# Sample-token attention of two linear-attention branches, four heads packed in 16 rows

## The diff under test

The sample rows of all four heads are put together as 16 rows (head, token). POOL copies the sample columns of k, v and o of each branch into a packed tile of 16 columns; then there is one transpose for all heads, one score product of 16x16 whose entries between different heads are masked to zero, and one intra product. The product with the incoming state takes the queries of each head in a 16-column tile that is zero in the other heads' columns, and adds the four products up in PSUM. The stabilisers are spread to the 16 rows by two more products in a new gate step (g6), with a further DVE part (g7). Norms and gates of the sample act on 16 rows at once, and there is one transpose back. The prompt's part is as before.

```diff
-                attn_q.extend([..., [("g4",)], [], [("g5",)], [], [("turn", "q")]])
+                attn_q.extend([..., [("g4",)], [], [("g5",)], [("g6",)], [], [("g7",), ("turn", "q")]])
...
-        b = [[]] + [[("at", g, x, i)] for i in (0, 2) for x in ("num", "nums")] + [[]]
+        b = [[]] + [[("at", g, "num", i)] for i in (0, 2)] + [[("at", g, "nums")]] + [[]]
...
             def attend(s):                                   # POOL
+                if s[2] in ("kts", "vts", "ots"):
+                    kind = s[1] + s[2][0]
+                    if kind == "rk":
+                        dve_did(pool, ("turn", "k"))
+                    else:
+                        drained(pool, last_unit(kind))
+                    pool.tensor_copy(heads4(columns[kind][:, :]), mats[kind][:, :, P:N]).then_inc(columns_packed, 1)
+                    return
...
+            def g6(s):                                       # TensorE
+                x_free(s)
+                dve_did(pe, ("g4",))
+                spread = cst[0:TS, C_SPREAD:C_SPREAD + RS]
+                small(xb(s)[0:RS, 0:4], spread, aa[0:TS, 4:8])
+                small(xb(s)[0:RS, 4:16], spread, gs_s[:, :, :].rearrange("p i h -> p (i h)")).then_inc(x_pe, 1)
...
-                    t, n = (slice(P, N), TS) if what[2:] else (slice(0, P), P)
-                    for h in range(HEADS):
-                        mm = pe.transpose(b[0:n, P * h:P * h + P], m[:, h, t], ident)
+                    if what[2:]:
+                        pe.wait_ge(columns_packed, PACKED_AT[g + what[0]])
+                        mm = pe.transpose(b[0:RS, 0:P], columns[g + what[0]][:, :], ident)
+                    else:
+                        for h in range(HEADS):
+                            mm = pe.transpose(b[:, P * h:P * h + P], m[:, h, 0:P], ident)
...
+                    if what == "scs":
+                        mm = small(b[0:RS, 0:RS], columns[g + "k"][:, :], q[:, :, P:N])
...
+                    if few:
+                        small(xb(s, 0)[0:RS, 0:EW], sws[:, :], v1s[:, :])
+                        for h in range(HEADS):
+                            mm = small(xb(s, 1)[0:RS, 0:EW], qs[:, h], s_smp[:, hh + h], h == 0, h == HEADS - 1)
...
                     for i in range(2):
-                        mm = small(b[:, EW * i:EW * i + EW], keys[:, h0 + i], vals[:, h0 + i])
+                        mm = small(b[:, EW * i:EW * i + EW], (kws if few else kw)[:, h0 + i], v1s[:, :] if few else v1[:, h0 + i])
...
-                    for h in range(HEADS):
-                        mm = pe.transpose(two(xb(s, h // 2), N)[:, h % 2, P:N], rt[0:TS, HEADS + h, 0:P], ident[0:TS, 0:TS])
+                    mm = pe.transpose(xb(s, 1)[:, 2 * N:2 * N + RS], rt[0:RS, HEADS, 0:P], ident[0:RS, 0:RS])
...
+            def g6(s):                                       # DVE (ACT then takes Exp of ps)
+                x_ready(dve, s)
+                own_(TT(packed[:, :, :], xb(s)[0:RS, 0:16].rearrange("p (i h) -> p i h", i=4),
+                        cst[0:RS, C_OWN:C_OWN + 4].unsqueeze(1).to_broadcast([RS, 4, HEADS]), ALU.mult))
+                own_.wait()
+                own_(dve.tensor_reduce(ps[:, :], packed[:, :, :], AX.X, ALU.add))
+                part()
+
+            def g7(s):
+                act_did(dve, ("g6",))
+                own_(TS_(kscale_s[:, :], cst[0:RS, C_OWN:C_OWN + 4], ps[:, S_WS:S_WS + 1], KSCALE, ALU.mult, ALU.mult))
+                part()
...
+                if what == "scs":                            # DVE: queries into their zeroed tile
+                    if g == "m":
+                        drained(dve, last_unit("mq"))
+                    spread = qs[:, :, :].rearrange("p g c -> p (g c)")[:, 0:3 * (RS + TS) + TS]
+                    for h in range(HEADS):
+                        c = h * (RS + TS)
+                        own_(dve.tensor_copy(spread[:, c:c + TS], mats[g + "q"][:, h, P:N]))
...
-            groups = ((P, 0, E_FL), (TS, HEADS, E_FLS))
+            groups = ((P, 0, HEADS, ex[:, E_FL:E_FL + HEADS]), (RS, HEADS, HEADS + 1, ps[:, S_FL:S_FL + 1]))
```

More of the change, by code:

```diff
@@ L25 @@
 TS = 4
+RS = HEADS * TS
 N = P + TS
@@ L45 @@
 C_SEL, C_QD, C_KD, C_KDS, C_GD, C_M01, C_NEG, C_GB = 640, 648, 652, 656, 660, 688, 716, 744
-C1 = 752
+C_SPREAD, C_OWN, C_MSKS, C_DKS, C_QDS = 752, 768, 772, 788, 804
+C1 = 805
 V_CW, V_AW, V_CB, V_LG, V_LB, V_RG, V_MG = 0, 31, 34, 35, 36, 37, 38
 NV = 39
-E_PR, E_IN, E_FL, E_WS, E_DC, E_INS, E_FLS, E_WSS, E_DCS = 0, 28, 32, 36, 40, 44, 48, 52, 56
-NE = 60
+E_PR, E_IN, E_FL, E_WS, E_DC, E_DCS = 0, 28, 32, 36, 40, 44
+NE = 48
+S_A, S_IN, S_FL, S_WS = range(4)
 RING, PAIR_SLOTS = 8, 4
@@ L193, in make_plan @@
                     attn_q.extend([[("ift",)], [("g1",)], [], [], [], [("g2",)], [], [("g3",)], [], [("g4",)], [],
-                                   [("g5",)], [], [("turn", "q")]])
+                                   [("g5",)], [("g6",)], [], [("g7",), ("turn", "q")]])
                 continue
@@ L343 @@
 ACT_AT, DVE_AT, X_AT, X_PREV, X_LAST = count_parts()
+PACKED_AT = {}
+for _s in PLAN:
+    if _s[0] == "at" and _s[2] in ("kts", "vts", "ots"):
+        PACKED_AT[_s[1] + _s[2][0]] = len(PACKED_AT) + 1
 UNIT_N = {(kind, i): u + 1 for u, (kind, i, _, _, _) in enumerate(UNITS)}
@@ L436, in hybrid_step @@
         attn_at = spot[0]
-        so = at("so", [P, 2 * HEADS, P], F32, spot[0])
+        so = at("so", [P, HEADS + 1, P], F32, spot[0])
         kw = sb("kw", [P, HEADS, P])
@@ L440, in hybrid_step @@
         sw = sb("sw", [P, HEADS, P])
-        sws = sb("sws", [P, HEADS, TS])
+        sws = sb("sws", [P, RS])
         rt_at = spot[0]
-        rt = sb("rt", [P, 2 * HEADS, EW])
+        rt = sb("rt", [P, HEADS + 1, EW])
         turn = at("turn", [P, HEADS, N], F32, rt_at)
@@ L448, in hybrid_step @@
         v1 = sb("v1", [P, HEADS, EW])
-        v1s = sb("v1s", [P, HEADS, EW])
+        v1s = sb("v1s", [P, EW])
+        qs = sb("qs", [P, HEADS, RS])
+        columns = {x: sb(f"columns_{x}", [P, RS]) for x in ("mk", "mv", "mo", "rk", "rv")}
+        packed = sb("packed", [RS, 4, HEADS])
+        ps = sb("ps", [RS, 4])
+        kscale_s = sb("kscale_s", [RS, HEADS])
+        gs_s = sb("gs_s", [TS, 3, HEADS])
         x_own = at("x_own", [P, KD, TW + 1], F32, attn_at)
@@ L518, in hybrid_step @@
         ready, ones_set, first_half = sem("ready"), sem("ones_set"), sem("first_half")
+        columns_packed = sem("columns_packed")
         scaled_by_pool, scaled_by_dve = sem("scaled_by_pool"), sem("scaled_by_dve")
@@ L949, in attend @@
                         drained(pe, last_unit("mq"))
-                    t, n = (slice(P, N), TS) if what == "scs" else (slice(0, P), P)
-                    for h in range(HEADS):
-                        mm = small(b[0:n, n * h:n * h + n], k[:, h, t], q[:, h, t])
+                    if what == "scs":
+                        mm = small(b[0:RS, 0:RS], columns[g + "k"][:, :], q[:, :, P:N])
+                    else:
+                        for h in range(HEADS):
+                            mm = small(b[:, P * h:P * h + P], k[:, h, 0:P], q[:, h, 0:P])
                 elif what in ("num", "nums"):
                     few = what == "nums"
-                    t, n = (slice(P, N), TS) if few else (slice(0, P), P)
-                    sc, vals, s_in = (sws, v1s, s_smp) if few else (sw, v1, s_prev)
                     act_did(pe, ("at", g, "vts" if few else "vt"))
@@ L959, in attend @@
                     act_did(pe, ("state", LAST_PAIR[g]))
-                    for i in range(2):
[L961 to L969, removed]
-                        mm = small(b[:, EW * i:EW * i + EW], keys[:, h0 + i], vals[:, h0 + i])
+                    if few:
+                        small(xb(s, 0)[0:RS, 0:EW], sws[:, :], v1s[:, :])
+                        for h in range(HEADS):
+                            mm = small(xb(s, 1)[0:RS, 0:EW], qs[:, h], s_smp[:, hh + h], h == 0, h == HEADS - 1)
+                    else:
+                        for i in range(2):
+                            cols = slice(EW * i, EW * i + EW)
+                            small(xb(s, 0)[:, cols], sw[:, h0 + i], v1[:, h0 + i])
+                        for i in range(2):
+                            cols = slice(EW * i, EW * i + EW)
+                            mm = small(xb(s, 1)[:, cols], q[:, h0 + i, 0:P], s_prev[:, hh + h0 + i])
+                elif what in ("upd", "upds"):
+                    few = what == "upds"
+                    act_did(pe, ("at", g, "kts" if few else "kt"))
+                    for i in range(2):
+                        mm = small(b[:, EW * i:EW * i + EW], (kws if few else kw)[:, h0 + i], v1s[:, :] if few else v1[:, h0 + i])
                 else:
@@ L1119, in g4 @@
                 part()
+            def g6(s):
+                dve_did(act, s)
+                own_(act.activation(ps[:, S_IN:S_WS + 1], ps[:, S_IN:S_WS + 1], ACT.Exp))
+                part()
             def w(s):
@@ L1123, in w @@
```

(104 more changed lines are left out.)

12 lines of the change are left out of this document (6 added, 6 removed).

## What the kernel has to compute

```python
def step(carry, inp):
    C, n, m = carry
    qc, kc, vc, ic, fc = inp
    F = cumsum(log_sigmoid(fc)); ig = ic
    logw = where(causal, F[..., :, None] - F[..., None, :] + ig[..., None, :], -inf)
    b = F + m[..., None]
    m_t = maximum(max(logw), b)
    wts, inter = exp(logw - m_t[..., None]), exp(b - m_t)
    s = einsum('blhd,bshd->bhls', qc, kc) * wts
    num = einsum('bhls,bshe->bhle', s, vc) + einsum('blhd,bhde->bhle', qc, C) * inter[..., None]
    den = sum(s) + einsum('blhd,bhd->bhl', qc, n) * inter
    h = num / maximum(abs(den), exp(-m_t))[..., None]
    ...
    C_new = C * dec[..., None, None] + einsum('bhs,bshd,bshe->bhde', ws, kc, vc)
```

## Where the time went without the edit

| | before |
|---|---|
| device time, median of 2 runs | 451.45 us |
| the profiled execution: time, span of its slowest core | 451.12 us, 449.3 us |
| busy PE, DVE, ACT, POOL | 98%, 42%, 28%, 17% |
| granted clock of that core, as a share of full speed | 0.965 |
| spans of the 8 cores | 444.0 to 449.3 us |
| DMA | 72.05 MB, mean 160 GB/s |

### Profiler output for the unedited kernel

One profiled execution on the slowest core, in us unless ns is written; L12 is line 12 of the kernel. 1 busy time (PEld: TensorE's weight loads), 2 busy tenths in 40 slices (PEclk: granted clock), 3 DMA queues, 4 the chain that ended last, 5 costly groups with the idle time before them and its releaser, 6 DMA issues.

```text
span 449.3 us, 9039 instructions; the slowest of 8 cores (444.0 to 449.3 us)
## 1 busy us (share of the span) xinstructions
PE 439.6 (98%) x3681; PEld 433.7 (97%) x3681; DVE 189.3 (42%) x588; ACT 126.7 (28%) x304; POOL 77.1 (17%) x82
## 2 busy tenths in 40 slices
PE   7999999999999999999999999999999999999994
PEld 7999999999999999999999999999999999999993
DVE  4889146325831701515682353368303532010212
ACT  2854043232212311312531241222425120000132
POOL 0499500004040012003001101020010001111410
PEclk9999899999999999999999999999999889898988
DMA  7999322423552353443225223536155898888811
GB/s 221 335 330 283 111 81 95 143 93 111 136 187 95 98 178 101 140 125 128 89 96 178 95 96 108 175 96 81 62 187 188 250 298 264 278 241 269 265 62 48
DMA packets 22784, 72.05 MB, mean 160 GB/s; under 512 B 3768, under 2 KB 5048, under 8 KB 22744
## 3 DMA queue, kind: packets, MB, share of 16 engines
q1 hardware_dynamic: 21976, 69.99, 50.5%
q0 software_dynamic: 480, 1.19, 0.9%
q10 hardware_dynamic: 288, 0.30, 0.2%
HBM read 69.74 MB, written 1.73 MB: 159 GB/s over the span
## 4 chain that ended last, share of the span: by engine, by line
PE 95%; DMA 2%; DVE 2%; ACT 1%; issue 0%; SPq 0%; DVEq 0%; ACTq 0%
PE u_bank L798 51%; PE t_bank L813 12%; PE t_bank L819 12%; PE t_bank L816 12%; PE x_bank L853 7%; DMA x_own<-in_xown 2%; PE x_bank L946 1%; DVE w_sc L1234 1%; PE x_bank L873 1%; DVE yt L1636 0%; ACT w_hi L1021 0%; DVE yr L1633 0%; ACT p_hi L1026 0%; PE x_bank L974 0%; DVE hx L1242 0%
## 5 line engine op out<-in xcount | busy, mean ns | idle before, releaser
L798 PE MATMUL u_bank<-hf,w_raw 128*128 128x132 f32 (+2 forms) x1472 | 187.2, 283 | 0.0
L798 PEld LDWEIGHTS u_bank<-hf,w_raw 128*128 128x128 f32 x1472 | 180.1, 195 | 1.0 <-issue 0.9
L816 PE MATMUL t_bank<-w_lo,p_hi 128*128 128x256 f32 x448 | 117.2, 279 | 0.0
L816 PEld LDWEIGHTS t_bank<-w_lo,p_hi 128*128 128x128 f32 x448 | 81.2, 189 | 0.0
L813 PE MATMUL t_bank<-w_hi,p_hi 128*128 128x256 f32 (+1 forms) x280 | 73.8, 292 | 0.3 <-ACT p_hi L1026 0.3
L819 PE MATMUL t_bank<-w_hi,p_lo 128*128 128x256 f32 (+1 forms) x280 | 70.9, 282 | 0.0
L813 PEld LDWEIGHTS t_bank<-w_hi,p_hi 128*128 128x128 f32 x280 | 50.0, 190 | 0.9 <-issue 0.8
L819 PEld LDWEIGHTS t_bank<-w_hi,p_lo 128*128 128x128 f32 x280 | 50.0, 191 | 0.3 <-DVEq L1219 0.2
L682 POOL TENSOR_TENSOR w_sc<-w_raw,ng 128x1024 f32<-128x1024 f32 x14 | 28.8, 2086 | 121.8 <-PE t_bank L819 88.3
L813 PE MATMUL t_bank<-w_hi_packed,p_hi 128*128 128x256 f32 x168 | 48.6, 289 | 0.0
L819 PE MATMUL t_bank<-w_hi_packed,p_lo 128*128 128x256 f32 x168 | 46.7, 278 | 0.0
(11 more groups left out here) (297 smaller groups left out, 461.9 us busy)
## 6 DMA issues: line engine op xcount, KB each, us to landing
w_raw<-in_wa SPq DMA_DIRECT2D x63, 512.0 KB, 3.4
w_raw<-in_wg SPq DMA_DIRECT2D x32, 512.0 KB, 5.2
w_raw<-in_wb SPq DMA_DIRECT2D x16, 512.0 KB, 5.4
w_raw<-in_wo SPq DMA_DIRECT2D x8, 512.0 KB, 5.4
p_raw<-in_xp SPq DMA_DIRECT2D x7, 512.0 KB, 14.0
x_own<-in_xown SPq DMA_DIRECT2D x2, 326.0 KB, 5.0
x_res<-in_xown SPq DMA_DIRECT2D x1, 528.0 KB, 8.8
s_smp<-in_st SPq DMA_DIRECT2D x1, 516.0 KB
```

Of the source, the lines that this page charges most:

```text
L798: mm = pe.matmul(u_bank[u % BANKS][:, 0:w], w_raw[:, slot, sub * blocks + k], x, start=(k == 0), stop=(k == blocks - 1))
L816: pe.matmul(out[:, 0:2 * P], p_hi[:, j, k], lo[:, k], start=False, stop=False)
```

## Measured

The edit saved 1.1% of the run time.

| | before | after |
|---|---|---|
| device time, median | 450.96 us (6 runs, 450.71 to 452.04) | 446.03 us (7 runs, 445.62 to 446.23) |
| ratio after to before | | 0.9886, 95% interval 0.9874 to 0.9898 |
| profiled execution, span of its slowest core | 451.12 us, 449.3 us | 445.99 us, 444.2 us |
| granted clock of that core | 0.965 | 0.964 |
| matmuls in the trace | 3681 | 3640 |

The change gains 4.9 us, 1.1%. Where four of the experiments ran (1, 2, 4 and 5), cores 0 to 3 had a lower granted clock (0.91 to 0.95) than cores 4 to 7 (0.98 to 0.99), for the kernel before as well, so of those runs only rows and spans of cores 4 to 7 are read.

What follows compares the result with a forecast made beforehand. TensorE was taken to bound the kernel; savings of 1.65 + 0.46 + 1.7 + 0.5 less 0.2 us for added products make 4.1 us, so 451.45 becomes 447.3 us, range 445.0 to 450.3.

Steps and rivals of the forecast that it cites:

- Each matmul that goes is time that goes: TensorE, busy 98% of the span with 95% of the chain: removing its matmuls shortens the time.
- DVE and ACT lose more than they get: Off the path: sample norms, gates and numerators go from four instructions to one; no separate time gain was counted.
- The transposes: Sample k, v, o of the mLSTM and k, v of the retention: 0.44 to 0.11 us each, 1.65 saved.
- The scores: Sample scores: eight instructions at 0.28 us become one score of about 0.05; 0.23 saved twice, 0.46.
- The numerators: Sample numerators, both steps of a branch: 1.96 us become ten instructions at 0.11, 1.1; 0.86 saved twice, 1.7.
- The transposes back: Sample transposes back in each branch: 0.34 us become 0.09; 0.25 saved twice, 0.5.
- The gate step: Two small products added on TensorE in the gate step, costing about 0.2 us.
- The way to slower: Five POOL copies each behind a 2.09 us weight scaling: TensorE loses up to 10.4 us, about 458; over 2% slower 0.03.

Runs made afterwards that it cites:

- 1: Kernel after with each of the five packed sample transposes issued four times: 3.3 and 2.9 us less than the kernel before at the same clock.
- 2: Kernel after with packed transposes, scores, intra products and transposes back each issued four times: 1.3 and 1.0 us less than the kernel before at the same clock.
- 4: Kernel after with 128 instead of 16 stationary columns in the sample's numerators: 5.0 and 4.9 us less than the kernel before at the same clock.
- 5: Kernel before with three of the four sample transposes left out: 1.9 and 1.8 us less than the kernel before at the same clock.

## Looking back

### Why the prediction was right, and where its sum was off

The main cause: TensorE is busy 98% of the span and waits for nobody where the sample's attention runs, so the time fell by what its instruction stream lost. The kernel went from 450.96 to 446.03 us (ratio 0.9886, interval 0.9874 to 0.9898). With the packed transposes, scores, intra products and transposes back each issued four times on TensorE, and the packed work left on all other engines, it took 458.19 us against 458.66 for the kernel before on the same chip: 0.9988 (0.9970 to 1.0006). That takes the gain away but for 1.4 us at most, of which TensorE's own stream explains an expected 0.9; so there is little or no room for a relief of DVE or ACT, although DVE had 5 us less work in the page. On another chip, on cores with a granted clock of 0.988 to 0.992, the kernel before took 438.8 us, the packed kernel with only its five transposes issued four times 435.5, and with all four kinds given back 437.5: each group of matmuls costs about its length in the stream (2.0 us from the second to the third, where the rows of these matmuls add up to 2.0).

- "Each matmul that goes is time that goes": held. The chain of the kernel after is 95% TensorE, as before. In the kernel before, with three of the four sample transposes left out and nothing else changed, cores at the same clock took 436.9 us instead of 438.8; the 15 matmuls are 1.6 us long.
- "DVE and ACT lose more than they get": held for DVE (189.3 to 184.3 us), hardly for ACT (126.7 to 126.6), and it made no difference, as neither bounds the kernel here.
- The transposes, 0.33 us saved five times: held to the hundredth. One operand takes 0.11 us instead of 0.44.
- The scores, from 0.28 us to an estimated 0.05: mis-sized. A packed score takes 0.14. Of the eight matmuls before, the later ones took 0.025 us each and the first 0.10; packing removes cheap ones and keeps the dear one, 0.12 of the 0.14. 16 moving columns cost no more than 4: the second matmul of the packed score also takes 0.025. The Trainium skill's "TensorEngine Tiling (Array Packing)", section "Instruction Overhead", says that a matmul has an overhead of some 60 cycles, so that one column is as slow as 60. The trace agrees: worked out from the page's figure, 60 cycles at 2.4 GHz are an estimated 0.025 us.
- The numerators, 0.86 us saved per branch: 0.75. The ten matmuls take 1.21 us and not 1.1, since the first one with a narrow stationary operand comes 0.1 us late. With 128 stationary columns in place of 16 the same ten took 1.11.
- The transposes back, 0.25 us saved per branch: 0.18, for the same reason as the scores (the one left takes 0.16, not 0.09; of the four before, the first took 0.15 and the others 0.06 each).
- The gate step, 0.2 us: 0.39, as the matmul behind it is late too (0.31 us for the first matmul of the tile, where 0.12 is usual).
- Missing from the sum, the gap behind each numerator step. The unit after it took 2.00 us instead of 1.80 before the change; two of four such gaps went, 0.4 us. It comes with the narrow stationary operand: with 128 columns (and so 128 output rows) in the kernel after, the matmul behind takes 0.12 instead of 0.32 us.
- Missing from the sum, and the largest miss, about 1.25 us: the tiles between the attention's steps. Identical tiles of 24 matmuls took 2.83 us in the kernel before and 2.74 after, at the full granted clock. Behind the numerators ten were slow before and two after, on all eight cores: 0.7 us. With one numerator step per branch instead of two in the kernel before, the tiles from the third on behind the step went to 2.73 us as well, until the transposes back; with three of four transposes taken out and both steps left, they stayed at 2.83. So the later tiles' pace goes with the second numerator step or with the place of the steps behind it, which moved too; the number of narrow products doesn't set it, as with 16 of them in a single step the third tile and those behind it were quick. Why the pace lasts over several tiles and units stays open.
- The other 0.55 us of that term are six tiles ahead of the numerators, slow on six cores of the kernel before and on none after. No run ties them to the change: with the sample's numerators given 128 stationary columns, TensorE's stream up to them is that of the kernel after, and most of these tiles were slow. This part of the gain may be chance. In time, the kernel with one step less gained 0.6 to 2.5 us, less than step, gap and tiles together (3.3), so of the tiles only the rows are shown, not their worth in time.
- The way to slower, TensorE waiting for POOL's copies behind a scaling of weights of 2.09 us: it didn't come about, though not because POOL was free. The first two copies did stand behind two scalings (3.84 us for the pair), but they were done at 209.2 us and the first packed transpose runs at 221.08; the copy of o ends 6 us ahead of its transpose and those of the retention 14 us or more. The five copies took 0.2 to 0.36 us, and no wait of TensorE names them.

The sum was 4.1 us; terms too large by 0.7 us (scores, numerators, gate step: 0.2 each, the transposes back 0.1) and terms left out of 1.65 us (gaps 0.4, tiles 1.25) make 5.05, and 4.9 were measured. The time lay in the range, but partly because errors of opposite sign met. Of the 1.3 us between the forecast of 447.3 and the measured 446.03, 0.5 come from the starting point: 451.45 us, a median of two runs, became 450.96 over six.

POOL ahead of the first packed transposes in the kernel after, core 2 (start us, us):

```profile
204.78 3.84 POOL L697 TENSOR_TENSOR w_sc<-w_raw,ng 128x1024 f32<-128x1024 f32 x2 [33.26 <-DMA w_raw<-in_wa]
208.56 0.29 POOL L772 COPY columns_mk<-mk 128x16 f32<-128x16 f32 x1
208.80 0.36 POOL L772 COPY columns_mv<-mv 128x16 f32<-128x16 f32 x1
```

The longest and the shortest of the five copies (busy us, mean ns | idle before):

```profile
L772 POOL COPY columns_mv<-mv 128x16 f32<-128x16 f32 x1 | 0.4, 358 | 0.0
L772 POOL COPY columns_rk<-rk 128x16 f32<-128x16 f32 x1 | 0.2, 197 | 1.5 <-DVEq L1271 1.5
```

### What to carry to other kernels

Where TensorE carries the chain, cost a change matmul by matmul from the chain in order of time, and look at the piece behind each step too: a short product costs its own time plus what it delays. Many tiny matmuls in a row are cheap but for the first, so packing them pays less than their count (0.14 us of 0.28 for the scores); packing the sample transposes, which move 128 columns, paid in full (0.33 of 0.44). Before a gain of a microsecond is put down to a change, look whether the untouched pieces kept their pace: here tiles that no edit touched differed by 0.09 us each between runs. A stationary operand of 16 columns instead of 128 cost 0.3 us per group of products here, and padding it with unused columns removed that in the rows; what it is worth in time was not measured against the kernel after.

### What the runs showed of the hardware

- Behind the sample's numerators, which have 4 or 16 stationary columns, the next 128-column weight load started 0.2 us late, in every branch and on every core; with the stationary operand widened to 128 columns (and with it the output, from 16 to 128 rows) it did not. The same 0.31 us stands behind the sample's scores, in both kernels, and there no run tells what makes it. The transposes with 4 stationary columns had no such gap (the unit behind them takes 1.83 us, as behind wide ones). The Trainium skill's "TensorE: Matmul & The Clock Gate", section "LDWEIGHTS (loading the stationary operand)", makes the load's time go by the number of stationary columns alone. By that rule narrow operands are never dearer, and the loads of the transposes do agree in sign: 82 ns at the least for the four-column form and 143 at the most for the 128-column form. The late load behind narrow products shows that the group as a whole can still be slower with them.
- An identical tile runs at one of two paces, 0.114 or 0.118 us per matmul, at a granted clock of 1.00, and mostly keeps its pace over several tiles. The pace differs between cores of one execution, and for one stream between runs.

Loads of the sample transposes and of the prompt's in the kernel before, by form (ns min/median/max):

```profile
L946 PEld LDWEIGHTS x_bank<-cst,mk x8: 82/112/143, 215.1 to 221.0; 128*128 128x128 f32 x4, 128*4 128x4 f32 x4
```
